# The second layer's forget logits: heads by tokens, cumulated beside the input product, spread by a store and a reload

**Trace summary.** How to read it: one execution, slowest core, us unless ns; L and a number is a source line. 1 busy time by engine, 2 the same in 40 slices (tenths; PEclk the granted TensorE clock), 3 DMA queues, 4 the chain that set the end, 5 groups by cost and what they waited for, 6 DMA issues and landing times. The chain is left out here.

```text
span 3770.0 us, 46666 instructions
## 1 busy us (share of the span) xinstructions
PE 3353.0 (89%) x16253; PEld 2812.9 (75%) x16253; DVE 2725.3 (72%) x3557; ACT 1872.8 (50%) x2136; POOL 742.9 (20%) x524
## 2 busy tenths in 40 slices
PE   7697754999999999999399977799999987999998
PEld 3485543888888888887298856589999987877776
DVE  8316545999999999999554236248988766878887
ACT  1225413777777777777134233233577854333332
POOL 0000002011011011010200000001333585545442
PEclk9798867999999999999589978899999998999999
DMA  7426106999999999998432301236555699999996
GB/s 294 174 78 262 54 30 239 386 383 386 386 384 383 387 383 381 389 385 344 175 106 89 96 6 45 84 138 211 210 190 201 256 347 353 359 365 379 366 370 260
DMA packets 221466, 972.17 MB, mean 258 GB/s; under 512 B 23120, under 2 KB 84816, under 8 KB 146448
## 3 DMA queue, kind: packets, MB, share of 16 engines
q1 hardware_dynamic: 168032, 760.08, 53.9%
q0 software_dynamic: 46816, 167.80, 11.9%
q10 hardware_dynamic: 6480, 42.47, 2.8%
HBM read 864.92 MB, written 105.35 MB: 257 GB/s over the span
## 5 line engine op out<-in xcount | busy, mean ns | idle before, releaser
L1399 DVE TENSOR_TENSOR w_low<-w_raw,w_high 128x2048 fp32r<-128x2048 f32 x399 | 907.5, 2288 | 72.0 <-ACT w_high L1335 69.9
L1335 ACT ACTIVATE w_high<-w_raw 128x2048 fp32r<-128x2048 f32 x399 | 765.8, 1919 | 301.5 <-PE ps L126 162.6
L124 PE MATMUL ps<-w_high,xT_high 128*128 128x512 f32 x1056 | 428.5, 406 | 20.5 <-issue 20.5
L2498 DVE TENSOR_TENSOR uv_lo<-uv_raw,uv_hi 128x2048 fp32r<-128x2048 f32 x128 | 293.5, 2293 | 183.5 <-ACT uv_hi L2302 171.9
L125 PE MATMUL ps<-w_low,xT_high 128*128 128x512 f32 x1056 | 412.3, 390 | 0.0
L126 PE MATMUL ps<-w_high,xT_low 128*128 128x512 f32 x1056 | 412.2, 390 | 0.0
L124 PE MATMUL ps<-h4T_high,uv_hi 128*128 128x384 f32 x1024 | 354.6, 346 | 16.4 <-ACT a_out L2339 11.2
L124 PE MATMUL ps<-uv_hi,w_hi 128*128 128x512 f32 x768 | 303.5, 395 | 48.2 <-DVE w_lo L2513 27.8
L125 PE MATMUL ps<-h4T_low,uv_hi 128*128 128x384 f32 x1024 | 345.0, 337 | 0.0
L126 PE MATMUL ps<-h4T_high,uv_lo 128*128 128x384 f32 x1024 | 344.9, 337 | 0.0
L2302 ACT ACTIVATE uv_hi<-uv_raw 128x2048 fp32r<-128x2048 f32 x128 | 244.7, 1912 | 145.5 <-PE ps L126 115.2
(11 more groups left out here) (516 smaller groups left out, 7051.7 us busy)
## 6 DMA issues: line engine op xcount, KB each, us to landing
w_raw<-in_w_gate_up SPq DMA_DIRECT2D x267, 1024.0 KB, 7.3
w_raw<-in_w_down SPq DMA_DIRECT2D x132, 1024.0 KB, 6.9
uv_raw<-in_peer_u SPq DMA_DIRECT2D x64, 1024.0 KB
uv_raw<-in_peer_v SPq DMA_DIRECT2D x64, 1024.0 KB
wbuf_ada<-in_w_ada SPq DMA_DIRECT2D x12, 2048.0 KB, 8.6
y_rows<-zero_y SPq DMA_DIRECT2D x1, 24576.0 KB, 64.8
a_rows<-a_out SPq DMA_DIRECT2D x128, 192.0 KB
g_rows<-spread ACTq DMA_DIRECT2D x12, 2048.0 KB
```

The costliest lines, as they stand in the source:

```text
L124: pe.matmul(out, l_hi, r_hi, start=first, stop=False)
L1335: act.activation(w_hi[:, n % SPLIT, :], w_raw[:, n % RAW, :], ACT.Copy).then_inc(s_wh, 1)
L1399: dve.tensor_tensor(w_lo[:, n % SPLIT, :], w_raw[:, n % RAW, :], w_hi[:, n % SPLIT, :].bitcast(F32), ALU.subtract).then_inc(s_wl, 1)
L2498: dve.tensor_tensor(uv_lo[:, n % 2, :], uv_raw[:, n % 2, :], uv_hi[:, n % 2, :].bitcast(F32), ALU.subtract).then_inc(s_lo, 1)
```

**Timings so far.**

| | us |
|---|---|
| median of three runs | 3767.64 |
| lowest and highest run | 3759.59, 3767.66 |
| span of the profiled execution, first to last instruction | 3770.0 |
| TensorE busy, share of the span | 3353.0, 89% |
| VectorE busy | 2725.3, 72% |
| ScalarE busy | 1872.8, 50% |
| mean granted clock of TensorE | 0.935 |

**Task.**

```python
proj = h @ w_in
u, q, k, v, f_logit, g_ssm, g_att = jnp.split(proj, IN_SPLITS_2, axis=-1)
y_ssm = s5_branch(u, ...)
...
# forgetting_attention, 8 heads of 128
q = head_rms_norm(q, q_g); k = head_rms_norm(k, k_g)
log_f = jax.nn.log_sigmoid(f_logit + f_bias)      # transposed to heads x tokens
cum = jnp.cumsum(log_f, axis=-1)
s = q @ k.T * scale + cum[..., None] - cum[:, :, None, :]
o = softmax(causal(s)) @ v
...
merged = sigmoid(g_ssm) * y_ssm + sigmoid(g_att) * y_att
```

**Change tried.** The f chunk goes out of the list of chunks. The logits are made with the weights of the eight heads as the stationary operand and the 512 tokens moving, into a bank of 8 rows, after the first unit of q, k and v. Bias, absolute value, exponential and logarithm go to ScalarE beside the next unit; VectorE makes the running sum with scans along the tokens. GpSimd's queue stores the 8 x 512 sums to DRAM and reloads them to all 128 partitions. The squares and sums of q and k are taken chunk by chunk, each after its own chunk, and the block between the product and the attention goes. The high and low parts of the state-space output, transposed, move into the memory of `merged`, in another order of columns. The chunk numbers and thresholds are shifted by one accordingly.

```diff
+    with ExitStack() as before_y:
+        merged = sb(before_y, "merged", [P, TT, D])
+    yT_over_early, yT_over_late = (sb(second, f"yT_{x}", [P, 2 * D], F32R) for x in ("high", "low"))
     ug = sb(second, "ug", [P, TT, 4 * CH])
     fox = ExitStack()
     qkv = sb(fox, "qkv", [P, TT, 3 * D])
-    f_log = sb(fox, "f_log", [P, TT, FH])
+    bias_f = sb(fox, "bias_f", [P, FH, SEQ])
+    diag = sb(fox, "diag", [P, P])
+    fgain_in = sb(fox, "fgain_in", [P, 2])
+    fgain_k = sb(fox, "fgain_k", [P, 1])
+    frn = sb(fox, "frn", [P, 2, TT, FH])
+    frt = sb(fox, "frt", [P, 2, TT, FH])
+    frtmp = sb(fox, "frtmp", [P, 2, TT, FH])
+    d_cum = nc.dram_tensor("cum_rows", [FH, SEQ], F32, kind="Internal").ap()
...
+    wf_raw = sb(stage, "wf_raw", [P, KT * FH])
+    wf_hi, wf_lo = (sb(stage, f"wf_{x}", [P, KT * FH], F32R) for x in ("high", "low"))
+    f_bias = sb(stage, "f_bias", [FH, 1])
+    f_log, f_abs = (gain3[0:FH, x * SEQ:(x + 1) * SEQ] for x in range(2))
+    cumT = sb(stage, "cumT", [FH, SEQ])
...
+    yT_hi = yT_over_early[:, :].rearrange("p (m q t) -> p q m t", m=TT, q=4)
+    yT_lo = yT_over_late[:, :].rearrange("p (q m t) -> p q m t", m=TT, q=4)
+    fsq = late.rearrange("p (m n) -> p m n", m=TT)
...
-    CHUNKS = ["u", "f"] + ["g"] * 4 + ["z"] * 4 + ["p"] * 6
+    CHUNKS = ["u"] + ["g"] * 4 + ["z"] * 4 + ["p"] * 6
...
-    U_END, F_END, G0, Z0, Q0 = last_of[0], last_of[1], last_of[1] + 1, last_of[5] + 1, last_of[9] + 1
+    U_END, Z0, Q0 = last_of[0], last_of[4] + 1, last_of[8] + 1
...
+    norm_of = {last_of[9 + c] + 1: c for c in range(4)}
...
+            sp.dma_start(wf_raw[:, :], t["w_f_2"]).then_inc(s_fin, 16)
+            sp.dma_start(f_bias[:, :], t["fox_forget_bias_2"].rearrange("(h o) -> h o", o=1)).then_inc(s_fin, 16)
+            for c, g in enumerate(("q_norm_g_2", "k_norm_g_2")):
+                sp.dma_start(fgain_in[:, c:c + 1], t[g].rearrange("(d o) -> d o", o=1)).then_inc(s_fin, 16)
...
+            pool.memset(diag[:, :], 0.0).then_inc(s_fc, 1)
+            pool.wait_ge(s_fc, 1)
+            pool.affine_select(out=diag[:, :], in_=diag[:, :], compare_op=ALU.is_ge, fill=-MASKED, base=0,
+                               pattern=[[-1, P]], channel_multiplier=1).then_inc(s_fc, 1)
+            pool.wait_ge(s_fcum, 1)
+            pool.dma_start(d_cum, cumT[:, :]).then_inc(s_fst, 16)
+            pool.wait_ge(s_fst, 16)
+            pool.dma_start(bias_f[:, :, :].rearrange("p h n -> p (h n)"),
+                           d_cum.rearrange("h n -> (h n)").partition_broadcast(P)).then_inc(s_fbe, 16)
+            pool.wait_ge(s_fbe, 16)
+            pool.wait_ge(s_fc, 2)
...
+            def forget_logits():
+                pe.wait_ge(s_flo, 1)
+                for k in range(KT):
+                    l = [w[:, k * FH:(k + 1) * FH] for w in (wf_hi, wf_lo)]
+                    mm = three(pe, ps[0:FH, 4, :], *l, h3T[0][:, k, :], h3T[1][:, k, :], k == 0, k == KT - 1)
+                mm.then_inc(s_fmm, 1)
...
                 unit(x)
-                if x == F_END:
+                if x == Q0:
+                    forget_logits()
+                if x == U_END:
                     turn_u()
...
+            act.wait_ge(s_fin, 64)
+            act.activation(wf_hi[:, :], wf_raw[:, :], ACT.Copy).then_inc(s_fhi, 1)
             for x in range(NU):
                 if x + 2 < NU:
                     high(x + 2)
-                if x - 1 == F_END:
+                if x == Q0 + 1:
+                    act.wait_ge(s_fmm, 1)
+                    act.activation(f_log, ps[0:FH, 4, :], ACT.Identity, bias=f_bias[:, 0:1]).then_inc(s_fev, 1)
+                    act.wait_ge(s_fev, 1)
+                    act.activation(f_abs, f_log, ACT.Abs).then_inc(s_fe, 1)
+                    act.wait_ge(s_fe, 1)
+                    act.activation(f_abs, f_abs, ACT.Exp, scale=-1.0).then_inc(s_fe, 1)
+                    act.wait_ge(s_fe, 2)
+                    act.activation(f_abs, f_abs, ACT.Ln, bias=1.0).then_inc(s_fe, 1)
+                if x in norm_of:
+                    c = norm_of[x]
+                    act.wait_ge(s_bank, 4 * (10 + c))
+                    if c:
+                        act.wait_ge(s_fr, c)
+                    act.activation(fsq, qkv[:, :, c * CH:(c + 1) * CH], ACT.Square).then_inc(s_fs, 1)
+                if x - 3 in norm_of and norm_of[x - 3] == 3:
+                    act.wait_ge(s_fr, 5)
+                    act.activation(frt[:, :, :, :], frn[:, :, :, :], ACT.Sqrt).then_inc(s_frt, 1)
+                if x - 1 == U_END:
...
+            dve.wait_ge(s_fhi, 1)
+            dve.tensor_tensor(wf_lo[:, :], wf_raw[:, :], wf_hi[:, :].bitcast(F32), ALU.subtract).then_inc(s_flo, 1)
+            st(dve.scalar_tensor_tensor(out=fgain_k[:, :], in0=fgain_in[:, 0:1], scalar=-FHD ** -0.5, in1=fgain_in[:, 1:2],
+                                        op0=ALU.mult, op1=ALU.mult))
...
+                if x == Q0 + 3:
+                    dve.wait_ge(s_fe, 3)
+                    st(dve.tensor_scalar(f_log, f_log, 0.0, None, ALU.min))
+                    st(dve.tensor_tensor(f_log, f_log, f_abs, ALU.subtract))
+                    for k in range(TT):
+                        at = slice(k * P, (k + 1) * P)
+                        st(dve.tensor_tensor_scan(cumT[:, at], ones[0:FH, :], f_log[:, at],
+                                                  cumT[:, k * P - 1:k * P] if k else 0.0, ALU.mult, ALU.add))
+                    dve.sem_inc(s_fcum, 1)
+                if x - 1 in norm_of:
+                    c = norm_of[x - 1]
+                    dve.wait_ge(s_fs, c + 1)
+                    dve.tensor_reduce(frn[:, c // 2, :, c % 2 * 4:c % 2 * 4 + 4], fsq.rearrange("p m (h d) -> p m h d", d=FHD), AX.X,
+                                      ALU.add).then_inc(s_fr, 1)
+                    if c == 3:
+                        dve.wait_ge(s_fr, 4)
+                        dve.tensor_scalar(frn[:, :, :, :], frn[:, :, :, :], 1.0 / FHD, EPS, ALU.mult, ALU.add).then_inc(s_fr, 1)
+                        dve.wait_ge(s_fr, 5)
+                if x - 4 in norm_of and norm_of[x - 4] == 3:
+                    inverse_root(dve, frn[:, :, :, :], frt[:, :, :, :], frtmp[:, :, :, :], (s_frt, 1))
     stage.close()
-
-
-    prep = ExitStack()
...
-            for n in range(2):
-                dve.wait_ge(s_fs, n + 1)
-                dve.tensor_reduce(frn[:, n, :, :], fsq[:, :, :].rearrange("p m (h d) -> p m h d", d=FHD), AX.X,
-                                  ALU.add).then_inc(s_fr, 1)
-            dve.wait_ge(s_fr, 2)
-            dve_steps(dve.tensor_scalar(frn[:, :, :, :], frn[:, :, :, :], 1.0 / FHD, EPS, ALU.mult, ALU.add))
-            dve.sem_inc(s_fr, 1)
-            inverse_root(dve, frn[:, :, :, :], frt[:, :, :, :], frtmp[:, :, :, :], (s_frt, 1))
...
-            act.activation(fsq[:, :, :], qkv[:, :, 0:D], ACT.Square).then_inc(s_fs, 1)
-            act.wait_ge(s_ft, 1)
-            act.activation(cumT[:, :], ps[0:FH, 1, :], ACT.Copy).then_inc(s_fte, 1)
-            for hd in range(FH):
-                act.wait_ge(s_fb, hd + 1)
-                act.activation(bias_f[:, hd, :], ps[:, 2 + hd % 2, :], ACT.Copy).then_inc(s_fbe, 1)
-            act.wait_ge(s_fr, 1)
-            act.activation(fsq[:, :, :], qkv[:, :, D:2 * D], ACT.Square).then_inc(s_fs, 1)
-            act.wait_ge(s_fr, 3)
-            act.activation(frt[:, :, :, :], frn[:, :, :, :], ACT.Sqrt).then_inc(s_frt, 1)
...
-            for hd in range(FH):
-                if hd >= 2:
-                    pe.wait_ge(s_fbe, hd - 1)
-                pe.matmul(ps[:, 2 + hd % 2, :], head_row[:, hd, :], cumT[:, :], start=True, stop=True).then_inc(s_fb, 1)
-    prep.close()
```

More of the change, by code:

```diff
@@ L1530, in emit @@
     second = ExitStack()
-    merged = sb(second, "merged", [P, TT, D])
+    with ExitStack() as before_y:
+        merged = sb(before_y, "merged", [P, TT, D])
+    yT_over_early, yT_over_late = (sb(second, f"yT_{x}", [P, 2 * D], F32R) for x in ("high", "low"))
     ug = sb(second, "ug", [P, TT, 4 * CH])
@@ L1541, in emit @@
     w_hi, w_lo = (sb(stage, f"win_{x}", [P, DEEP, UK * CH], F32R) for x in ("high", "low"))
-    yT_hi, yT_lo = (sb(stage, f"yT_{x}", [P, 4, SEQ], F32R) for x in ("high", "low"))
+    wf_raw = sb(stage, "wf_raw", [P, KT * FH])
[3 more added lines that the diff above has]
+    cumT = sb(stage, "cumT", [FH, SEQ])
     early, late = merged[:, 0:2, :].rearrange("p m d -> p (m d)"), merged[:, 2:4, :].rearrange("p m d -> p (m d)")
@@ L1557, in emit @@
     units = []
-    CHUNKS = ["u", "f"] + ["g"] * 4 + ["z"] * 4 + ["p"] * 6
+    CHUNKS = ["u"] + ["g"] * 4 + ["z"] * 4 + ["p"] * 6
     for at, kind in enumerate(CHUNKS):
[L1560 to L1565, removed]
+        src = (t["w_ug_2"][at, :, :] if kind in "ug" else t["ssm_w_glu_2"][at - 5, :, :] if kind == "z" else
+               t["w_qkv_2"][at - 9, :, :])
+        depth = 4 if kind == "z" else KT
+        for k in range(0, depth, UK):
```

(80 more changed lines are left out.)

**Forecast.** TensorE was taken to pace the input product. 38.5 + 17.8 + 2.5 - 5.5 - 1 - 1 = 51.3 us, plus perhaps 1 us in the attention, off 3767.6 us gave 3715 us, between 3703 and 3728 us.

**Effect.** Faster: a run takes 1.3% less time than it did.

| | before | after |
|---|---|---|
| median, us | 3766.21 | 3715.84 |
| lowest to highest of four runs, us | 3759.59 to 3767.66 | 3709.64 to 3724.65 |
| span of the profiled execution, us | 3770.0 | 3714.7 |
| mean granted clock of TensorE | 0.935 | 0.941 |

The kernel became 50.4 us faster; the ratio of the times is 0.9868 with a 95% interval of 0.985 to 0.9887. The forecast was 3715 us. The column before has one run more than the table ahead of the prediction, and its median is 3766.21 instead of 3767.64 us.

A forecast was written before the change was run, and what follows sets the result against it.

The forecast's parts named there:

- The gap: Between the product's last emptied bank and the attention: 38.5 us go, only the barrier's half microsecond stays.
- room beside TensorE: Product's last 49 us: TensorE busy 48.41, VectorE 8.58, ScalarE 13.89 us; moved work fits, only new matmuls cost time.
- the chunk of 8 columns: In the input product: the f chunk's matmuls, 1894.87 to about 1912.7 us, go from the path, 17.8 us.
- 2.5 us of clock: Product steps behind the f chunk, where the clock was still low (0.68): an estimated 2.5 us regained.
- 1 us of a wait: In the product: TensorE now waits about 1 us for emptied u banks, which the f chunk hid.
- The 24 matmuls: In the product: new logits matmuls of 512 moving columns at 0.23 us each add 5.5 us.
- The small loads ahead of the first weights: At the start of the product's block: they may cost a microsecond or so, counted as 1 us.
- a higher clock: At the attention's start: a slightly higher clock, perhaps 1 us gained.
- A slow reload: Reload to 128 partitions delays the attention's start by 52 us, about 3768 us; chance within 0.3% 0.03, slower 0.02.
- waits of ScalarE and VectorE: In the product: waits hold back splits, attention 52 us later, about 3768 us; chance within 0.3% 0.03, slower 0.02.
- The sum: Over the stage: 51.3 us saved, plus perhaps 1 us in the attention, taken from 3767.6 us.

**Why the prediction was right.**

The main cause of the gain: a block of serial work between the input product and the attention went to stand beside the product, where TensorE sets the pace. Before, a gap of 38.96 us lay between the last emptied bank of the product and the attention's first instruction; now it is 0.30 us. That is 38.66 of the 49.73 us by which the stage, from the start of the product's block to the end of the attention, became shorter in the profiled executions (456.36 to 406.63 us). The median of the times fell by 50.4 us (3766.21 to 3715.84 us).

Point by point:

- The gap was forecast to shrink by 38.5 us, with half a microsecond left for the barrier; it shrank by 38.66 us. The reason given, that VectorE and ScalarE have room beside TensorE, held: TensorE was busy in 88.00 of 88.00 us at the product's end with the moved work beside it. That the place does most of it, and not less work alone, is shown by a run with the changed kernel's own steps of ScalarE, VectorE and GpSimd put back behind the product: the gap was 26.35 us and the time 3740.79 us. The other 12.61 us to the old 38.96 us are the shorter chain; 4.20 us of the old one went by before its first VectorE step, which waited for small loads. Conversely, with the spreading done by matmuls again but beside the product, the gap was 0.31 us.
- Without the chunk of 8 columns (the forget logits as 96 matmuls) the product was to save 17.8 us of matmuls and 2.5 us of clock, less 1 us of a wait that the chunk used to hide: 19.3 us. From the product's first matmul to the first emptying of a bank of the gates the product took 67.76 us before and 48.48 us after, 19.28 us less. The single terms held too. The chunk took 17.74 us from its first matmul to the next step's. From there to the first emptying of a bank of the gates it was 26.03 us before and is 23.38 us now, 2.65 us less with the clock at 1.00. Against this stand 0.69 us for the wait and 0.42 us by which the u chunk's own matmuls took longer (23.99 to 24.41 us). Why the old form was dear is shown by a run that put its 96 matmuls ahead of the new ones: TensorE stayed busy, yet its granted clock went from 1.00 (2.4 GHz) to 0.50 (1.2 GHz), and the stage became 18.97 us longer, of which 10.8 us would be the matmuls at a clock of 1.00 (an estimate from their step there).
- The 24 matmuls that make the logits now were priced at 5.5 us; the last of them started 5.30 us after the first, at a clock of 1.00, so that with its own step of 0.23 us they took 5.53 us. The rest of the product, from the first emptying of a bank of the gates to the last emptied bank, took 6.00 us more (260.40 to 266.40 us), so about half a microsecond is left for all the work that moved beside the product.
- The small loads ahead of the first weights were priced at 1 us; the first matmul came 2.72 us later after the block's start (23.50 to 26.22 us). This was the term that was mis-sized, and no row stood behind its 1 us. The weights' first split waited 6.24 us for its load. With the small loads issued behind the first weights, 2.09 us of the 2.72 came back. The tables on GpSimd's queue were issued just behind the first weights before the change and ahead of them after it; whether these tables or the small transfers themselves held the weights up was not separated.
- The attention was to gain perhaps 1 us from a higher clock; it became 0.51 us shorter. Its first 13 us ran at a mean clock of 0.61 instead of 0.57: the product's full clock did not last through its sparse first steps.
- A slow reload, or waits of ScalarE and VectorE that hold back the splits of the weights, were the ways in which the forecast could have failed. The reload landed 10.3 us after its issue, 97 us ahead of the attention, and TensorE, which needs the splits, had no idle time in the stretch with the moved work.

The sum had 52.3 us including the attention; the stage shows 49.73 us. The errors of the single terms, 1.7 us at most, all but one on the same side, lie well within the scatter of the times of 8 to 15 us. So the mechanism was right, but that the forecast of 3715 us lies within 1 us of the measured 3715.84 us is luck: it was taken from 3767.6 us, while the median of the four runs before was 3766.21 us, and the sum was about 2 us too large.

**What to carry to other kernels.**

A block that stands between two others and waits on itself costs its whole chain; if its inputs come chunk by chunk from a product that TensorE paces, its steps cost little or nothing beside it. Look first for a stretch with no work of its neighbours in it, as between 2199 and 2238 us here, and then for slack in the stretch ahead of it. A product with few output columns is worth turning round, so that the long side moves: here 24 matmuls that take 5.53 us in all stand for 96 that took 17.74 us. Small loads go behind the first big load that the next stage waits for: here the first matmul came 2.09 us earlier that way.

**What the runs showed of the hardware.**

TensorE's clock can fall while the profile shows it busy all the time. Matmuls of 128 x 128 weights against 8 moving columns ran at a clock of 1.00 and a step of 0.11 us at first, then at 0.50 and 0.21 us, with TensorE busy in 4.00 of 4.00 us both at 1.00 and at 0.50 (from 2054 and from 2062 us in the run that has them ahead of the new form). Weights of 128 x 8 against 512 moving columns, the same products turned round, kept 1.00 over all 24 of them (0.23 us each). Matmuls with only 8 rows of operands (8 x 128 against 8 x 512) began at 0.43 us for a pass and a clock of 1.00, and the last two of 16 took 0.86 us each at the lower clock.

ScalarE loads a table for the exponential and another one for the logarithm, in the timeline of ACT of the changed kernel:

```profile
2064.45 1.28 ACT L1786 ACT_TABLE_LOAD   x1
2065.75 0.63 ACT L1786 ACTIVATE gain<-gain 8x512 f32<-8x512 f32 x1
2066.39 1.28 ACT L1788 ACT_TABLE_LOAD   x1
2067.69 0.63 ACT L1788 ACTIVATE gain<-gain 8x512 f32<-8x512 f32 x1
```

The Trainium skill's page "ScalarE: Activation LUTs", section "Table sets: the hidden batching unit", names a set that holds both functions, so that one load would do. The trace has two of 1.28 us each; they lie beside TensorE's work, which has no idle time there, and cost nothing here. The 1283 ns for a load that the Trainium skill's page "ScalarE: Activation LUTs" gives in its section "What ACT_TABLE_LOAD costs" agree; the drain of 1380 ns that it adds does not show, since the second load starts 0.01 us after the activation ahead of it ends, and each activation starts 1.30 us after its load does.
